# Layer norm of tile 4 of v queued in two parts around the copies of tile 6's transposes; variance in one step from tile 4 on

## The edit

The two row sums and the rest of `v_ln` become two functions. For tile 4 the sums are queued where `v_ln` stood, and the rest is queued in the round of tile 5, behind the transposes and copies of tile 6. For all tiles from 4 on the two VectorE steps of the variance become one, which gives its negative, and the root takes that with a scale of -1.

```diff
--- before.py
+++ after.py
@@ -507,23 +507,36 @@
         elif i == NTT:
             nt_load(i, xh_d, 16, waits)
 
-    def v_ln(tt):
+    st_ln = {}
+
+    def v_ln_sums(tt):
         b = v_bank(tt, 0)
         pv = ps[:, b:b + 2, :].rearrange("p a c -> p (a c)")
         bks = [bank[b], bank[b + 1]]
-        stb = Buf("st_ln")
+        stb = st_ln.setdefault(tt, Buf("st_ln"))
         P.op("act", lambda e: e.activation(out=junk, in_=pv, func=AF.Identity, scale=-1.0 / 1024,
                                            accum_out=sc(ST_VS + tt)), reads=bks, writes=[stb, junk_b])
         P.op("act", lambda e: e.activation(out=junk, in_=pv, func=AF.Square, scale=1.0 / 32,
                                            accum_out=sc(ST_VQ + tt)), reads=bks, writes=[stb, junk_b])
-        P.op("dve", lambda e: e.tensor_tensor(out=sc(ST_VT + tt), in0=sc(ST_VS + tt), in1=sc(ST_VS + tt),
-                                              op=ALU.mult), reads=[stb], writes=[stb])
-        P.op("dve", lambda e: e.tensor_tensor(out=sc(ST_VR + tt), in0=sc(ST_VQ + tt), in1=sc(ST_VT + tt),
-                                              op=ALU.subtract), reads=[stb], writes=[stb])
-        rstd_of(sc(ST_VR + tt), sc(ST_VR + tt), stb)
+
+    def v_ln_rest(tt):
+        b = v_bank(tt, 0)
+        pv = ps[:, b:b + 2, :].rearrange("p a c -> p (a c)")
+        bks = [bank[b], bank[b + 1]]
+        stb = st_ln[tt]
+        P.op("dve", lambda e: e.tensor_scalar(out=sc(ST_VR + tt), in0=sc(ST_VS + tt), scalar1=sc(ST_VS + tt),
+                                              scalar2=sc(ST_VQ + tt), op0=ALU.mult, op1=ALU.subtract),
+             reads=[stb], writes=[stb])
+        P.op("act", lambda e: e.activation(out=sc(ST_VR + tt), in_=sc(ST_VR + tt), func=AF.Sqrt, scale=-1.0,
+                                           bias=sc(ST_EPS)), reads=[stb], writes=[stb])
+        P.op("dve", lambda e: e.reciprocal(out=sc(ST_VR + tt), in_=sc(ST_VR + tt)), reads=[stb], writes=[stb])
         P.op("dve", lambda e: e.tensor_scalar(out=vn_v(tt), in0=pv, scalar1=sc(ST_VS + tt),
                                               scalar2=sc(ST_VR + tt), op0=ALU.add, op1=ALU.mult),
              reads=bks + [stb], writes=[vn_b[tt]])
+
+    def v_ln(tt):
+        v_ln_sums(tt)
+        v_ln_rest(tt)
 
     ln_half_b = {}
 
@@ -687,6 +700,8 @@
             v_mm(tt, 1, 0)
         if tt + 1 < NTT:
             x_pe(tt + 1)
+        if tt == 5:
+            v_ln_rest(4)
         if tt == 4:
             v_bn_norm(2, "act")
             x_a(6, (2,))
@@ -702,7 +717,10 @@
         if tt > 4:
             v_mm(tt, 1, 0)
         v_mm(tt, 1, 1)
-        v_ln(tt)
+        if tt == 4:
+            v_ln_sums(tt)
+        else:
+            v_ln(tt)
         if tt + 4 <= NTT:
             x_load(tt + 4)
         if tt + 4 > NTT:
```

## The computation

```python
h    = rmsnorm(x, norm_pre)                      # (B, S, 2048)
proj = h @ w_in                                  # (B, S, 7168)
xa, ga, u, vb, gb, q, gc = split_cols(proj, ...) # 1024 columns each
...
# spatial gating, in chunks of 128 positions
vn = layernorm(vb, ln_g, ln_b)                   # over the 1024 columns of v
...
def layernorm(x, g, b):
    mu = mean(x); xc = x - mu
    return xc * rsqrt(mean(xc * xc) + EPS) * g + b
...
y   = concat(rmsnorm(ya), rmsnorm(yb), rmsnorm(yc))
out = x + rmsnorm(y @ w_out, norm_post)
```

## Baseline

| what | value |
|---|---|
| time, median of 3 runs | 1244.34 us (1243.36 to 1245.09) |
| the profiled execution's own time | 1244.14 us |
| its span on the slowest core (core 1) | 1242.3 us |
| spans of cores 0 to 7 | 1240.5, 1242.3, 1241.7, 1240.7, 1238.9, 1242.0, 1239.7, 1238.6 us |
| TensorE busy | 1217.8 us, 98% of the span |
| VectorE, ScalarE, GpSimd busy | 491.0, 467.6, 216.1 us |
| chain that ended last | TensorE 96%, DMA 1%, VectorE 1%, ScalarE 1%, issue 1% |

### Its profile

The page is one execution under the profiler, slowest core; times in us unless marked ns, Lnnn a source line. Parts: engine busy times, 40 slices in busy tenths (PEclk is TensorE's granted clock), DMA queues, the critical chain, the costliest instruction groups (busy, mean ns, idle before and its releaser), DMA issues.

```text
span 1242.3 us, 17879 instructions; the slowest of 8 cores (1238.6 to 1242.3 us)
## 1 busy us (share of the span) xinstructions
PE 1217.8 (98%) x6248; PEld 584.5 (47%) x6248; DVE 491.0 (40%) x787; ACT 467.6 (38%) x865; POOL 216.1 (17%) x206
## 2 busy tenths in 40 slices
PE   5999999999999999999999999999999999999997
PEld 3445544444444455555554444444444444444444
DVE  4467533322323233444453223333332544343434
ACT  4367634322221322222225555555632232323232
POOL 1000001121121011112121101211232222222222
PEclk9999999999999999999999999999999999999999
DMA  9875412653324451645435441452695482543231
GB/s 218 224 207 141 88 65 72 111 100 67 61 62 83 79 98 43 107 86 93 94 69 102 81 85 31 78 93 68 161 208 140 170 271 84 160 145 120 85 120 68
DMA packets 50937, 137.82 MB, mean 111 GB/s; under 512 B 22785, under 2 KB 35201, under 8 KB 37137
## 3 DMA queue, kind: packets, MB, share of 16 engines
q0 software_dynamic: 7632, 50.86, 24.4%
q1 hardware_dynamic: 43218, 85.83, 22.5%
HBM read 153.39 MB, written 29.36 MB: 147 GB/s over the span
## 4 chain that ended last, share of the span: by engine, by line
PE 96%; DMA 1%; DVE 1%; ACT 1%; issue 1%; SPq 0%; DVEq 0%; POOLq 0%; ACTq 0%
PE ps L280 95%; PE ps L283 1%; DMA mem_pages<-x 1%; DVE mem_pages L400 0%; ACT mem_pages L394 0%; ACT mem_pages L1092 0%; SPq L292 0%; DVE mem_pages L1230 0%; ACT L1092 0%; DVE stat L1087 0%; ACT mem_pages L584 0%; PE ps L784 0%; DVEq L1321 0%; ACT mem_pages L414 0%; DVE mem_pages L1097 0%
## 5 line engine op out<-in xcount | busy, mean ns | idle before, releaser
L280 PE MATMUL ps<-mem_pages 128*128 128x512 bf16 (+2 forms) x5784 | 1193.5, 368 | 4.3 <-ACT mem_pages L414 2.8
L280 PEld LDWEIGHTS ps<-mem_pages 128*128 128x128 bf16 x5784 | 558.0, 98 | 622.9 <-issue 15.4
L775 POOL TENSOR_TENSOR mem_pages<-mem_pages 128x512 f32<-128x512 f32 x72 | 91.1, 1266 | 599.5 <-ACT mem_pages L768 597.1
L762 ACT ACTIVATE mem_pages<-mem_pages,small_c 128x512 bf16<-128x512 f32 x96 | 68.8, 716 | 275.7 <-DVE mem_pages L834 148.4
L1199 DVE SCALAR_TENSOR_TENSOR mem_pages<-ps,stat,mem_pages 128x512 f32<-128x512 f32 (+1 forms) x130 | 96.5, 742 | 161.9 <-PE ps L280 144.1
L1207 POOL TENSOR_TENSOR mem_pages<-mem_pages 128x512 f32<-128x512 f32 (+1 forms) x65 | 81.2, 1250 | 250.1 <-ACT jk L1203 250.1
L1203 ACT ACTIVATE jk<-mem_pages 128x512 bf16<-128x512 f32 (+1 forms) x65 | 40.5, 623 | 215.1 <-DVE mem_pages L1199 215.1
L965 DVE TENSOR_TENSOR mem_pages<-mem_pages 128x526 f32<-128x526 f32 (+3 forms) x80 | 56.1, 702 | 101.2 <-ACT mem_pages L959 95.9
L824 DVE TENSOR_TENSOR mem_pages<-ps,mem_pages 128x512 f32<-128x512 f32 x32 | 22.1, 691 | 141.0 <-PE ps L280 141.0
L810 DVE CAST mem_pages<-ps 128x512 bf16<-128x512 f32 (+1 forms) x24 | 14.4, 602 | 129.3 <-PE ps L280 126.1
L794 ACT ACTIVATE mem_pages<-ps 128x512 f32<-128x512 f32 x96 | 54.5, 591 | 22.1 <-PE ps L280 18.7
(11 more groups left out here) (67 smaller groups left out, 431.0 us busy)
## 6 DMA issues: line engine op xcount, KB each, us to landing
mem_pages<-w_pages POOLq DMA_DIRECT2D x44, 1024.0 KB, 10.9
mem_pages<-x SPq DMA_DIRECT2D x32, 1024.0 KB, 8.6
out<-mem_pages SPq DMA_DIRECT2D x15, 1024.0 KB, 5.6
y_scr<-mem_pages SPq DMA_DIRECT2D x96, 128.0 KB, 1.9
mem_pages<-y_scr SPq DMA_DIRECT2D x12, 1024.0 KB, 14.3
mem_pages<-w_pages POOLq DMA_DIRECT2D x8, 512.0 KB, 21.2
mem_pages<-mem SPq DMA_DIRECT2D x2, 1024.0 KB, 6.0
mem_pages<-mem_norm SPq DMA_DIRECT2D x1, 1024.0 KB
```

The source lines that it names most:

```text
L280: return lambda e: e.matmul(out, lhsT=lhsT, rhs=rhs, start=start, stop=stop)
L762: P.op("act", lambda e: e.activation(out=yv, in_=tmp, func=AF.Copy, scale=gbr[:, c:c + 1]), reads=[tmp_b[i], gbr_b], writes=[ring_b[r]])
L775: P.op("pool", lambda e: e.tensor_tensor(out=accl_v if last else acc, in0=acc, in1=dst, op=ALU.add), reads=[dst_b, acc_b[tb]], writes=[acc ...
```

## A guess before measuring

TensorE was taken to bound the kernel: its 2.84 us wait less 0.35 gives 2.5 us on every core; core 5, at 1242.0 us, ends last near 1239.5, plus 1.84 makes 1241.3 us, range 1239.5 to 1243.3.

## Timing with the edit

The edit hardly moved the run time (-0.36%).

| | before | after |
|---|---|---|
| time, median of 8 runs | 1244.71 us | 1240.01 us (1239.55 to 1241.22) |
| ratio, with its 95% interval | | 0.9964 [0.9954, 0.9974] |
| the profiled execution's own time | 1244.14 us | 1240.11 us |
| its span on the slowest core | 1242.3 us (core 1) | 1238.5 us (core 7) |
| spans of the 8 cores | 1238.6 to 1242.3 us | 1237.3 to 1238.5 us |

The account below looks back on a forecast made before the run.

Parts of the forecast that it names:

- What made the wait: Before tile 6's matmuls: tile 7's scaling delays tile 4's variance and root, and the ScalarE copy behind them, so TensorE waits 2.84 us.
- The stop itself: Ahead of tile 6's matmuls: the wait of 2.84 us less 0.35 us left over gives 2.5 us on every core.
- The shorter variance: Layer norm variance on VectorE: off TensorE's path, so it gains nothing.
- the slack of which the prediction warned: Tile 8's scaling ended some 1.2 us before TensorE needed it; with TensorE further ahead that goes, 0.1 us allowed.
- The term that was too small: Core 1's 16 matmuls after the wait took 5.30 us against 3.5; 1.8 us more may come back there.
- Core 5 in the one profile: Core 5, at 1242.0 us with full clock, gains 2.5 us alone and should end last, near 1239.5.
- Does it last?: After the stop: all later work is matmuls back to back, so the gain should last.
- The forecast's bad case: Tile 5's delayed norm holds tile 7's copy: same-size wait plus clock fall, about 1247 us; chance of slower 0.05.

## Looking back

### Why the prediction was right, and which of its terms was too small

The main cause of the measured 4.5 us is one stop of TensorE, ahead of the matmuls of tile 6. The copy that fed them stood in ScalarE's queue behind the root of tile 4's layer norm, the root waited 2.67 us for the variance on VectorE, and VectorE was at a scaling of 2.35 us for tile 7. The change lets the copy pass. With the new order alone, the variance still in two steps, the kernel took 0.9967 of the time before [0.9954, 0.9979]; with the whole change 0.9964 [0.9954, 0.9974]. Of the gain about 2.75 us are the stop's own length, on every core, and about 1.5 us the fall of TensorE's clock that used to follow the stop on most cores. The forecast of 1241.3 us had the mechanism and was 1.3 us too high; that the measured 1240.01 us lay inside its range is owed to a range that reached 1.8 us down, for the second of these two terms stood at nothing in the sum.

- **What made the wait.** The prediction read the chain as scaling, variance, root, copy, matmul. With the scaling put one round later the wait fell from 2.84 to 0.62 us on the layer norm as it was, so that chain holds. Before, the copy's input was ready long before it began: on core 1 the transposes started at 67.45 us and were 1.06 us long, the copy started at 73.67 us. The Trainium skill, page "TensorE: Matmul & The Clock Gate", under "Architectural detail", says that ScalarE and VectorE take their queues strictly first in, first out; the trace agrees, the copy standing behind a root for which ScalarE was idle 2.67 us.
- **The stop itself: 2.5 us forecast, 2.75 measured.** The sum took 2.84 us and left 0.25 us at tile 6 and 0.1 us at the transposes of tile 8. Measured from start to start of TensorE's rows, the stop had cost 3.0 us (9.91 us against 6.90 without a wait), a little more than its row of 2.84. What is left at tile 6 is 0.26 us (7.33 us for 32 matmuls against 7.07), as forecast, and nothing at tile 8. So 2.75 us came back.
- **The shorter variance: nothing, but as the sum of two effects.** The prediction held it to be off TensorE's path. Alone, in the old order, it gave a ratio of 1.0001 [0.9991, 1.0010], and the whole change and the new order alone cannot be told apart by their times. The traces show that it is on the path all the same. With two steps the chain at tiles 4 and 5 is 0.15 us longer each, the scaling of tile 8 comes 0.30 us later, and TensorE waits 0.24 us there: the slack of which the prediction warned is used up, and it is the shorter step that saves it. Against that, in both kernels with the one step a wait on a cast near 675 us is 0.5 or 0.6 us on every core instead of 0.2; why was not tried. That the two nearly cancel is luck.
- **The term that was too small: the clock on the slowest core.** The prediction saw that 16 matmuls after the stop took 5.30 us on core 1, and that core 5 kept the full clock (there they took 3.61 us). It took the fall of the clock for core 1's alone: core 5 should gain 2.5 us and end last. But whether the clock falls after this stop is not a property of a core. In the profile before, the four cores on which it fell had a mean granted clock over the span of 0.997 or less, and the others 0.998 or more. By that sign (not a strict one: with the scaling of tile 7 put off, one core had 0.997 without a fall here) it fell on 114 of 168 core spans in 21 executions of the kernel before, on every core between 10 and 17 times of 21, and on the slowest core in 17 of 21. In the 8 executions after the change no core showed it. So the time of the slowest core mostly held both costs. With TensorE kept at work during the stop by matmuls of no use, the 16 matmuls took 3.61 us on every core and the slowest core's span fell from 1242.9 to 1241.4 us: about 1.5 us of the gain are the clock's, though the interval of the times, 0.9981 to 1.0001, just includes nothing. From there to the new order alone it is another 2.55 us (1243.23 to 1240.68), the stop's.
- **Do the terms add up?** 2.75 and 1.5 us, less the 0.35 us by which the wait on the cast grew, make 3.9 us. Measured were 4.5 us by the ratio, with an interval of 3.2 to 5.7; the rest is not resolved.
- **Core 5 in the one profile.** It gained 3.9 us and not 2.5 although its clock had not fallen. It had reached the matmuls ahead of the stop at 68.84 us before and at 67.19 after, 1.65 us earlier, with the program unchanged up to there. 1.65 and 2.75, less 0.35 us for the longer wait on the cast, make 4.05, of which 3.9 are left at the end. Over the eight cores that point lay between 66.06 and 68.84 us in the profile before; what spreads it was not tried. So it was chance that core 5 ended nearly last there, and the forecast stood on it.
- **Does it last?** Yes, nearly: what comes later on TensorE is back to back, and of later waits only the one on the cast grew. The forecast's bad case, a new stop at tile 7 because tile 5's delayed norm holds its copy, did not come true: tile 7's copy ended at 77.19 us (76.20 and 0.99), while TensorE had 16 matmuls of tile 6 to do from 75.51 until about 79.0 us. Its price of 1247 us does not follow from its terms either: 1241.3 and 2.84 and 1.8 make 1245.9.

### What to carry to other kernels

Where an engine's queue mixes a quick operation that feeds the bottleneck with a chain that crosses to another engine and back, queue the quick one ahead of the point at which the chain comes back, not behind the whole chain. Read two costs off a stop of TensorE: its own length, and what the matmuls just behind it take longer. And before calling a small saving on another engine free, look at the next place where the bottleneck has little slack: here 0.15 us saved twice decided whether TensorE waited 0.24 us at tile 8. When the metric is the slowest of eight cores, what one profile shows on one core may happen to any of them the next time; cost it for the slowest core, not for the core on which the profile happened to show it.

### What the runs showed of the hardware

- The same stop of TensorE, 2.84 or 2.85 us long on all eight cores, was followed by a lower granted clock on cores 0 to 3 and by the full clock on cores 4 to 7 in one execution (windows of 0.50 on core 1 and 1.00 on core 5 between 76 and 78 us, so 1.2 and 2.4 GHz); with a stop of 2.69 us, in the kernel with the shorter variance alone, it fell on cores 0, 1, 4, 5, 6 and 7 and not on 2 and 3. The Trainium skill, page "TensorE: Matmul & The Clock Gate", Part 1, tells of these two levels, set by how busy TensorE has been; the trace agrees as to the levels, and filling the stop with matmuls kept 1.00 on all eight cores of the one execution that was profiled.
- The fall, where it came, cost 1.4 to 1.7 us (16 matmuls in 4.98 to 5.30 us instead of 3.61), about half as much as the stop itself. After stops of 0.61 or 0.62 us, with the scaling of tile 7 put off, the clock stayed at 1.00 on all eight cores of one execution.
- A step on VectorE over one column with two column operands took 0.27 us, and each of the two that it replaces 0.15 or 0.16 us: one instruction less saved 0.15 us of the chain, most of it the gap of some 0.1 us between the two.
